# Five norms: POOL adds the tiles of squares, TensorE averages two or three; the output stage divided anew

## The diff under test

For five norms POOL adds tiles of squares into tile 0 as they come: the first 6 tiles at mo0, mo1 and ffn2, the first 7 at mix and final. TensorE then multiplies the table with tile 0 and with those left over (3 or 2 tiles in place of 8). After the last norm's squares ScalarE multiplies each tile by its column of `final_norm`; once the reciprocal root is there, VectorE multiplies three pairs of tiles and POOL one pair, SyncE stores three pairs and ScalarE's queue one.

```diff
+SUMMED = {"mo0": 6, "mo1": 6, "mix": 7, "ffn2": 6, "final": 7}
...
+            def add_square(tag, k):
+                if 0 < k < SUMMED[tag]:
+                    do("square_sum", tag, k)
...
                 def evac(panel, b, n):
                     do("mo_evac", layer, panel, b, n)
+                    add_square(tag, panel)
                     return ((mo_y, (layer, panel)),)
 
                 for panel in range(KT):
                     project(f"w_out{layer}", [panel], f"y{layer}", S, evac, keep=True)
-                    if panel > 1:
-                        do("mo_stat", layer, panel - 2, sbank, freed)
+                do("mo_stat", layer, n_sum - 1, sbank, freed)
                 settle()
-                do("mo_stat", layer, KT - 2, sbank, freed)
-                do("mo_stat", layer, KT - 1, sbank, freed)
+                for panel in range(n_sum, KT):
+                    do("mo_stat", layer, panel, sbank, freed)
...
                     second.append(("next_split", f"ffn{n}", panel, last_chunk[f"ffn{n}_up", FT - 1]))
+                    if n == 2:
+                        second.append(("final_scale", panel))
+                    add_square("mix" if n == 1 else "final", panel)
...
                 second.append(("next_split", "mix", panel, last_chunk["att_out", KT - 1]))
+                add_square("ffn2", panel)
...
 # SyncE
                 elif kind == "final":
-                    for k in range(KT):
+                    for k in range(0, 6, 2):
                         on.wait_ge(*fin.past(k))
-                        sp.dma_start(outT[:, k, :], res[:, k, N_META:T]).then_inc(stored, 16)
-                    on.wait_ge(stored, 16 * KT)
+                        sp.dma_start(outT[:, k:k + 2, :], res[:, k:k + 2, N_META:T]).then_inc(stored, 16)
+                    on.wait_ge(stored, 16 * 4)
...
 # POOL
+                elif kind == "square_sum":
+                    tag, k = a
+                    total, ready = square(tag, 0)
+                    if k == 1:
+                        on.wait_ge(*ready)
+                    else:
+                        on.wait_ge(*sq_sum.past((tag, k - 1)))
+                    tile, ready = square(tag, k)
+                    on.wait_ge(*ready)
+                    g.tensor_tensor(total, total, tile, ALU.add).then_inc(*sq_sum.up((tag, k)))
+                elif kind == "final":
+                    on.wait_ge(*rs.past("final"))
+                    on.wait_ge(*fin_c.past(7))
+                    x = res[:, 6:8, N_META:T]
+                    g.tensor_tensor(x, x, rstd[:, 0:S].unsqueeze(1).broadcast_to([P, 2, S]), ALU.mult).then_inc(
+                        *fin_p.up(6))
...
 # ScalarE
+                elif kind == "final_scale":
+                    k, = a
+                    on.wait_ge(*squarer("final", k).past(("final", k)))
+                    s.activation(x1(k), x1(k), ACT.Copy, scale=col("final", k)).then_inc(*fin_c.up(k))
+                elif kind == "final":
+                    on.wait_ge(*fin_p.past(6))
+                    s.dma_start(outT[:, 6:8, :], res[:, 6:8, N_META:T]).then_inc(stored, 16)
...
 # VectorE
                 elif kind == "final":
                     on.wait_ge(*rs.past("final"))
-                    for k in range(KT):
-                        v.scalar_tensor_tensor(x1(k), x1(k), col("final", k), rstd[:, 0:S], ALU.mult,
-                                               ALU.mult).then_inc(*fin.up(k))
+                    for k in range(0, 6, 2):
+                        on.wait_ge(*fin_c.past(k + 1))
+                        x = res[:, k:k + 2, N_META:T]
+                        v.tensor_tensor(x, x, rstd[:, 0:S].unsqueeze(1).broadcast_to([P, 2, S]), ALU.mult).then_inc(
+                            *fin.up(k))
...
 # TensorE, "stat"
-                    for k in range(KT):
+                    first = SUMMED.get(tag, 1) - 1
+                    if first:
+                        on.wait_ge(*sq_sum.past((tag, first)))
+                    for k in range(first, KT):
                         on.wait_ge(*squarer(tag, k).past((tag, k)))
-                        last = pe.matmul(banks[b][:, 0:n_tok], tab("ones_d"), sq_tile(k), start=(k == 0),
-                                         stop=(k == KT - 1))
+                        last = pe.matmul(banks[b][:, 0:n_tok], tab("ones_d"), sq_tile(0 if k == first else k),
+                                         start=(k == first), stop=(k == KT - 1))
...
 # TensorE, "mo_stat"
-                    on.wait_ge(*mo_sq.past((layer, k)))
+                    first = k == SUMMED[f"mo{layer}"] - 1
+                    on.wait_ge(*(sq_sum.past((f"mo{layer}", k)) if first else mo_sq.past((layer, k))))
```

More of the change, by code:

```diff
@@ L469, in build @@
         sq_a, sq_v, sq_p = (signal(f"squared_by_{n}") for n in ("scalar", "vector", "pool"))
+        sq_sum = signal("squares_summed")
         in_hi, in_lo = signal("input_hi"), signal("input_lo")
@@ L521, in build @@
         at_m, at_max, at_neg, at_rec, at_p = steps_of("att_by_vector", "masked", "max", "neg", "rec", "p")
-        fin = signal("final")
+        fin, fin_c = signal("final"), signal("final_scaled")
+        fin_p = signal("final_by_pool")
         SRC = {
@@ L712, in mix_out @@
                 sbank, freed = bank.take()
+                tag, n_sum = f"mo{layer}", SUMMED[f"mo{layer}"]
                 def evac(panel, b, n):
                     do("mo_evac", layer, panel, b, n)
+                    add_square(tag, panel)
                     return ((mo_y, (layer, panel)),)
@@ L1299, in build, with square @@
             sq_v if k % 2 and tag in ("x0", "mix", "ffn2", "final") else sq_a
+        def square(tag, k):
+            if tag in ("mo0", "mo1"):
+                layer = int(tag[2])
+                return MO[layer][1][:, k, :], mo_sq.past((layer, k))
+            return STAT[tag][0](k), squarer(tag, k).past((tag, k))
         TOK = {
@@ L2550, in tensor_program @@
                     layer, k, b, freed = a
-                    on.wait_ge(*mo_sq.past((layer, k)))
+                    first = k == SUMMED[f"mo{layer}"] - 1
+                    on.wait_ge(*(sq_sum.past((f"mo{layer}", k)) if first else mo_sq.past((layer, k))))
                     after(on, freed)
-                    last = pe.matmul(banks[b][:, 0:S], tab("ones_d"), MO[layer][1][:, k, :], start=(k == 0),
-                                     stop=(k == KT - 1))
+                    last = pe.matmul(banks[b][:, 0:S], tab("ones_d"), MO[layer][1][:, 0 if first else k, :],
+                                     start=first, stop=(k == KT - 1))
                     if k == KT - 1:
```

## The program it belongs to

```python
def rms_norm(x, g):
    y = x * rsqrt(mean(x * x, axis=-1) + 1e-6)
    return y * g
# layers 0 and 1 (norms "mo0", "mo1"):
y = concat(...) @ w_out[l];  x = x + rms_norm(y, post_norm[l])
# second block; h has 16 meta tokens more (272) up to the mixer
h = h + 0.5 * swiglu(rmsnorm(h, ffn1_norm), ...)
h = h + mixer(rmsnorm(h, mix_norm), ...)            # norm "mix"
h = h + 0.5 * swiglu(rmsnorm(h, ffn2_norm), ...)    # norm "ffn2"
out = rmsnorm(h, final_norm)[:, 16:]                # norm "final"
```

## The kernel as it stood

| | |
|---|---|
| time, median of 3 | 1378.75 us (1375.69 to 1380.05) |
| profiled execution, its span | 1378.82 us, 1377.0 us |
| TensorE (PE) busy | 1270.8 us, 92% |
| VectorE, ScalarE, POOL busy | 62%, 45%, 12% |
| chain that ended last, by engine | PE 72%, VectorE 15%, ScalarE 8% |
| mean granted clock of TensorE | 0.967 |
| period of a `w_out1` panel with one statistics tile (matmuls at 502.23 and 505.51) | 3.28 us |
| last residual add, last square (VectorE) | start 1366.28 and 1366.74 us, 0.42 us each |
| Ln and Exp of the last norm (ScalarE) | start 1369.73 us (0.47) and 1370.24 us (0.42) |
| one multiplication of two tiles, 128x512, on VectorE | 0.69 us |

### Profiler output for the unedited kernel

One profiled execution on the slowest core, in us unless ns is written; L12 is line 12 of the kernel. 1 busy time (PEld: TensorE's weight loads), 2 busy tenths in 40 slices (PEclk: granted clock), 3 DMA queues, 4 the chain that ended last, 5 costly groups with the idle time before them and its releaser, 6 DMA issues.

```text
span 1377.0 us, 23838 instructions
## 1 busy us (share of the span) xinstructions
PE 1270.8 (92%) x9682; PEld 1208.0 (88%) x9682; DVE 854.3 (62%) x1492; ACT 626.1 (45%) x1078; POOL 168.8 (12%) x166
## 2 busy tenths in 40 slices
PE   6988689978799689999999999988999999999997
PEld 6977678858689489999998999988999999999997
DVE  5677944235666457666548774567845657777642
ACT  5765422134444546444434334554345445654431
POOL 3126210010000101212001200002300000122200
PEclk9999989799999789999999999999999999999999
DMA  6433210003245137555543653324555435655560
GB/s 242 152 119 111 78 31 16 1 31 108 87 135 160 48 123 246 177 176 165 169 134 102 194 166 123 108 92 151 184 160 165 151 125 182 219 186 186 161 199 33
DMA packets 53597, 185.78 MB, mean 135 GB/s; under 512 B 6768, under 2 KB 8944, under 8 KB 53232
## 3 DMA queue, kind: packets, MB, share of 16 engines
q1 hardware_dynamic: 53056, 181.23, 41.5%
q10 hardware_dynamic: 432, 3.03, 0.6%
HBM read 183.19 MB, written 1.05 MB: 134 GB/s over the span
## 4 chain that ended last, share of the span: by engine, by line
PE 72%; DVE 15%; ACT 8%; issue 3%; POOL 1%; DMA 1%; ACTq 0%; DVEq 0%; POOLq 0%
PE bank L2343 19%; PE bank L2346 19%; PE bank L2344 19%; DVE wl L1808 3%; ACT wh L1457 2%; PE bank L2355 2%; PE bank L2446 1%; PE bank L2414 1%; PE bank L2401 1%; DVE zl L1900 1%; DVE sqr L1904 1%; PE bank L2364 1%; ACT scb L1688 1%; PE bank L2463 1%; ACT L1434 1%
## 5 line engine op out<-in xcount | busy, mean ns | idle before, releaser
L2343 PE MATMUL bank<-xh,wh 128*128 128x256 f32 (+1 forms) x2008 | 586.7, 292 | 20.5 <-DVE xl L2042 10.2
L2346 PE MATMUL bank<-xh,wl 128*128 128x256 f32 (+1 forms) x2008 | 575.0, 286 | 6.1 <-DVE wl L1808 6.1
L2344 PE MATMUL bank<-xl,wh 128*128 128x256 f32 (+1 forms) x2008 | 575.8, 287 | 0.0
L1808 DVE TENSOR_TENSOR wl<-raw,wh 128x1024 fp32r<-128x1024 f32 (+1 forms) x343 | 421.8, 1235 | 235.7 <-ACT wh L1457 234.2
L1457 ACT ACTIVATE wh<-raw 128x1024 fp32r<-128x1024 f32 (+1 forms) x343 | 356.1, 1044 | 317.2 <-PE bank L2346 305.3
L2343 PEld LDWEIGHTS bank<-xh,wh 128*128 128x128 f32 x2008 | 383.9, 191 | 30.3 <-issue 21.8
L2346 PEld LDWEIGHTS bank<-xh,wl 128*128 128x128 f32 x2008 | 385.4, 192 | 7.5 <-DVE wl L1808 7.5
L2344 PEld LDWEIGHTS bank<-xl,wh 128*128 128x128 f32 x2008 | 384.7, 192 | 0.8
L1408 POOL TENSOR_TENSOR hl<-tmp,hh 128x272 fp32r<-128x272 f32 (+1 forms) x44 | 53.4, 1214 | 451.5 <-ACT hh L1721 451.5
L2343 PE MATMUL bank<-hh,wh 128*128 128x272 f32 (+1 forms) x352 | 100.3, 285 | 0.0
L2344 PE MATMUL bank<-hl,wh 128*128 128x272 f32 (+1 forms) x352 | 100.2, 285 | 0.0
(11 more groups left out here) (351 smaller groups left out, 1610.5 us busy)
## 6 DMA issues: line engine op xcount, KB each, us to landing
raw<-w_ffn_gate SPq DMA_DIRECT2D x44, 512.0 KB, 4.1
raw<-w_ffn_up SPq DMA_DIRECT2D x44, 512.0 KB, 4.2
raw<-w_a_w_in SPq DMA_DIRECT2D x29, 512.0 KB, 3.5
raw<-w_ffn_down SPq DMA_DIRECT2D x32, 448.0 KB, 3.4
raw<-w_w_out SPq DMA_DIRECT2D x16, 512.0 KB, 3.7
raw<-w_b_w_in SPq DMA_DIRECT2D x16, 512.0 KB, 4.1
raw<-w_ffn_down SPq DMA_DIRECT2D x16, 512.0 KB, 3.6
raw<-w_ret SPq DMA_DIRECT2D x16, 512.0 KB, 3.6
```

The lines of the kernel that those rows point to most:

```text
L1808: v.tensor_tensor(lo[:, c], raws[n % N_RAW][:, c], hi[:, c].bitcast(F32), ALU.subtract).then_inc(*w_lo.up(n))
L2343: pe.matmul(ps, hi[:, c], x_hi(k), start=(k == 0), stop=False)
L2344: pe.matmul(ps, hi[:, c], x_lo(k), start=False, stop=False)
L2346: last = pe.matmul(ps, lo[:, c], x_hi(k), start=False, stop=(k == kt - 1))
```

## Expected

TensorE was taken to bound the kernel where the change acts (busy 92% of the span, 72% of the chain). Gains of 6.8 + 2.9 + 1.9 = 11.6 us, less about 1 us for waits, gave 1368 us, range 1364.5 to 1372.5.

## On the chip

New time over old: 0.9961, so close to no change.

The changed kernel takes 1373.88 us (median of 22 runs, 1364.63 to 1377.72) against 1378.76 us before (22 runs, 1375.69 to 1381.62): a ratio of 0.9961 with an interval of 0.9949 to 0.9973, so 5 us faster where 11 were forecast. The profiled execution spans 1372.8 us (1377.0 before).

The account below looks back on a forecast made before the run.

Parts of the forecast that it names:

- A statistics matmul is paid in full, wherever it stands: TensorE around mo0, mo1, mix and ffn2: panels run back to back, so each removed 256-token tile saves about 0.45 us.
- Six wide tiles at mix, 2.9 us: At mix: six statistics tiles of 272 tokens, about 0.48 us each, leave TensorE, saving 2.9 us.
- five at ffn2: At ffn2: five tiles of 0.45 us leave TensorE, part of 6.8 us for 15 tiles at mo0, mo1 and ffn2.
- POOL's adds stay off the path: At the norms: adds of about 1.04 us each, far less than a panel; sums close while the last panel runs.
- The way to a slower kernel, adds that hold up VectorE: POOL's 27 adds hold up VectorE 1.04 us each, delaying weight splits: 28 us lost, about 1395 us; slower had chance 0.03.
- The end, 1.9 us forecast: After the last squares: Ln starting 0.8 us earlier plus 1.1 us from scaling and stores, together 1.9 us.
- ScalarE's scaling and table load would delay Ln: At the end: scaling tile 7 (0.4 us), then table load (1.28 us), put Ln near 1368.9, gaining only 0.8 us.
- the term of the scaling and the stores, 1.1 us: At the end: scaling shrinks from 3.25 to about 2.1 us, with four double-size stores and the last ending alike: 1.1 us.
- I take off about 1 us for waits for split weights: On TensorE: some saved time returns as waits, since the two splitting engines used those pauses to catch up; about 1 us.

## Review

### Why the prediction was right in direction and wrong in size

**Faster: right.** The kernel went from 1378.8 to 1373.9 us, ratio 0.9961. The forecast was 1368 us with a range of 1364.5 to 1372.5, so the gain was less than half of the 10.6 forecast and the time lay outside.

**"A statistics matmul is paid in full, wherever it stands": this is the step that failed.** I priced each tile at 0.45 us and put 4.5 us for ten tiles at mo0 and mo1 into the sum. The main cause of the shortfall is that these two sums brought nothing. With the sums at mo0 and mo1 alone the kernel took 1379.7 us beside 1379.0 before (ratio 1.0005, 0.999 to 1.0021), and the whole change without them took 1374.5 us (ratio 0.9964 against 0.9961 with them). The tiles did leave TensorE: up to the end of the wait of 4.3 us that follows each of the two norms, while ScalarE and VectorE make the next input, the stages were 2.12 and 1.87 us shorter. Behind the wait, in code that isn't changed, 1.49 and 1.15 us were lost again, with the granted clock at 0.82 against 0.85 and at 0.91 against 0.93. Over the whole stages the clock went from 0.88 to 0.85 at mo0 and from 0.92 to 0.90 at mo1, and the time from 66.52 to 65.89 us and from 76.18 to 75.46 us, against 2.25 us forecast for each. The rest went at the last retention norm: with the two sums alone, the stretch around it took 129.84 us against 128.22, its clock fallen. The trace of the kernel before already showed both 4.3 us waits and the clock below 1.00 around them. When unread matmuls filled part of these waits, and of two later ones, the clock with the sums was no lower than without (0.91 and 0.95 against 0.90 and 0.92), the same tiles were worth 2.0 and 3.3 us in the traces, and the distance between the filled kernels with and without the change was 10.3 us (1382.3 and 1372.0), near the forecast, though of the growth from 5 us the larger part is the kernel before, which the filling made 3.3 us slower. The Trainium skill, in "TensorE: Matmul & The Clock Gate", Part 1 (the HAM clock gate), calls the throttled state the default, which activity releases. The traces agree: the clock fell in or behind idle stretches, and from 558 to 854 us, where TensorE was busy almost throughout, it was 1.00 in both kernels.

**The clock was left out of the sum altogether.** The trace of the changed kernel loses 1.77 us from the retention's gate panels to the `av` projection and 1.49 us at `att_out`, in code that isn't changed, behind waits that are as long as before (2.90 us at the retention norm). With five tiles of unread matmuls in the one wait and two in the other these stages were back at 128.22 and 22.93 us. The loss at the retention norm is in all five traces of unfilled kernels with some of the sums (129.64 to 130.04 us), that at `att_out` in two of them only. The time of that kernel, 1371.8 us against 1373.9, fits a loss of about 2 us, but the intervals overlap. Over the runs the mean granted clock was 0.966 before (76 runs) and 0.961 in the changed kernel (22 runs).

**"Six wide tiles at mix, 2.9 us" and "five at ffn2": right.** 2.67 and 2.15 us in the trace, at clock 1.00 on both sides. With the sum at mix undone alone the kernel took 1377.2 us, 3.3 us more than the changed one.

**POOL's adds stay off the path: right, though their size was not.** I took 1.04 us from another line; they took 1.44 us beside VectorE's weight splits and 0.77 us (median) at the later norms, always less than a panel. The way to a slower kernel, adds that hold up VectorE, isn't in the traces: VectorE's split of a weight panel took 1.23 us (median) before and after.

**The end, 1.9 us forecast, 0.8 found.** That ScalarE's scaling and table load would delay Ln was foreseen, and Ln began 2.34 us after the start of the last square, where it had been 2.99. Mis-sized was the term of the scaling and the stores, 1.1 us: from Ln to the end of the span it was 7.2 us (1372.8 - 1365.6), before 7.3 us (1377.0 - 1369.7). VectorE's three pairs took 2.96 us and not 2.1: two took 0.69 us each, but the second, started while POOL's pair ran, took 1.75 us. The same 1.75 us stands in the traces of all five kernels with this output. From VectorE's last product to the end of the span 3.3 us passed with the new stores (1372.8 - 1369.5) and 3.1 us with the old ones (1377.0 - 1373.9). With the old output behind the short sum the stage from `down` to the end took 71.97 us, 0.9 us less than with the new one. The Trainium skill, in "GPSIMD Engine Reference", section 1 (Specifications), says that it shares its SBUF interfaces with VectorE, which contend when a VectorE instruction has two SBUF inputs; these products have two. The trace agrees for the second, 1.75 us against 0.69 alone, but the first, which overlapped POOL's for 0.6 us, was not slower.

**"I take off about 1 us for waits for split weights": no such wait came.** TensorE's idle time ahead of the matmuls that wait for a split (high input, low weights) was 5.8 us in all, against 6.1 before. The 1 us taken off moved the forecast towards the measured time for a reason that did not occur.

**The sum with what was found.** Of the 11.6 us added up, 4.5 at mo0 and mo1 brought nothing and 1.1 at the end did not come, which leaves 6.0; measured were 4.9. The clock lost at the retention norm is of the size of the rest, but that is not shown by the times.

What stays open: why the clock stays down longer behind mo0 and mo1, and what decides whether it falls at the retention norm. The whole change without the sums at mo0 and mo1 ran these stages at 0.86 and 0.91 too, so the sums are not needed for it. I expected that with the sum at mix undone it would not fall there; it did.

### What to carry to other kernels

TensorE work that is taken away shortly ahead of a wait of TensorE can come back as time at the lower clock; price it only after reading the granted clock behind that wait, and trust a removed matmul in full only in stretches at clock 1.00 on both sides. Compare two traces by stages cut at the same instruction, with the clock beside each, before looking for a cause among the changed lines. Think twice before handing POOL a product to run beside VectorE products of two SBUF tensors at the very end (here one of them took 1.75 us in place of 0.69), and before putting ScalarE work ahead of the table load that the last norm waits for. And read a group's instructions one by one: the mean of such three hides which one was slow.

### What the hardware showed that I had not expected

- One and the same kernel spread over 13 us in 22 runs, in step with the clock: the three runs at a mean of 0.966 took 1364.6 to 1365.0 us, the other nineteen, at 0.955 to 0.962, 1372.1 to 1377.7 us.
- A VectorE product of 128x512 took 1.75 us when it started during a POOL product of the same shape (1.72 us), and 0.69 us before and after it, in all five traces with this output.
- The part ahead of `w_out0`, whose code is the same in all kernels, took from 296.6 to 304.0 us in the ten traces, so the spans of two single traces differ by more than this change is worth.
- The clock also fell behind a stretch without a long wait: at the last attention head TensorE waited 0.83 us among short matmuls, and `att_out` then ran at 0.93, in two of five traces.
- Filling a 4.3 us wait with seven unread plain-float32 tiles did not keep the clock up there (0.92 at mo1) and cost 2.0 us (76.18 to 78.21 us) in the kernel before, though 1.3 us of the wait were left: the low clock fell later, on matmuls that TensorE had to do.
